# Row turns and router logits between the output products of a hybrid encoder's mixer, and output weights split into the attention's buffers

## The diff under test

The turn of a row group and its logits are taken out of the sequence at the tile's end. Turn and logits of groups 0 to 2 stand between the output products of later groups; those of group 3 stand in the next tile's first head pair, ahead of chunks 9 and 12 of its projections (the turn's banks are then 6 and 2). That first pair leaves the loop and has a table of attention steps of its own. VectorE's order is changed: the first halves of two groups' residuals come ahead of their norms, and the last two of the four token splits (`x_low`) come behind the norms of groups 0 and 1. Two output weights (1 and 2) are split in the last merge block into the attention's `o_hi` and `o_lo`, and the first two weights of the next tile are both split ahead of its first projection.

```diff
+FIRST_AT = {"scores": (4, 15, 25, 35), "norm": (10, 20, 30, 40), "turn": (13, 24, 34, 44), "values": (16, 26, 36, 48)}
+TURN_AT, LOGITS_AT = 9, 12
+def attention_schedule(first):
+    steps = FIRST_AT if first else STEP_AT
...
+        if first and chunk in (TURN_AT, LOGITS_AT):
+            yield ("turn rows", "logits")[chunk == LOGITS_AT], 0
...
+TURN_BANK = [(3, 4), (3, 4), (3, 4), (6, 2)]
+LOG_BANK = [5, 5, 5, 2]
...
-        out_hi = [w_hi[:, 0, :], w_hi[:, 1, :]] + [o_hi[:, j * D:(j + 1) * D] for j in range(2)] \
+        out_hi = [w_hi[:, 0, :]] + [o_hi[:, j * D:(j + 1) * D] for j in range(2)] + [w_hi[:, 1, :]] \
...
@@ vector
+                def out_low(j):
+                    dve.wait_ge(w_hi_ok, n1 + j + 1)
+                    dve.wait_ge(w_used, n1)
+                    dve.tensor_tensor(out_lo[j], raw_out(j)[0], out_hi[j].bitcast(F32), ALU.subtract)\
+                       .then_inc(w_lo_ok, 1)
...
+                    if last:
+                        out_low(1)
+                        out_low(2)
...
                 if t < NT - 1:
-                    x_low(t)
+                    x_low(t, (0, 1))
...
-                for s in range(2):
-                    for half in range(2):
-                        residual(s, half, half + 1)
-                    moments(s)
-                    norm(s)
+                residual(0, 0, 1)
+                residual(1, 0, 1)
+                residual(0, 1, 2)
+                moments(0)
+                norm(0)
+                residual(1, 1, 2)
                 offset(0)
+                moments(1)
+                norm(1)
+                copy_turned(t, 0)
+                offset(1)
+                if t < NT - 1:
+                    x_low(t, (2, 3))
                 residual(2, 0, 3)
-                offset(1)
                 residual(2, 1, 4)
                 moments(2)
                 norm(2)
+                copy_turned(t, 1)
+                offset(2)
+                residual(3, 0)
                 if t < NT - 1:
-                    dve.wait_ge(w_hi_ok, n0 + N_TILE + 1)
-                    dve.tensor_tensor(w_lo[:, 0, :], w_raw[:, 0, :], w_hi[:, 0, :].bitcast(F32), ALU.subtract)\
-                       .then_inc(w_lo_ok, 1)
-                copy_turned(0)
-                residual(3, 0)
-                offset(2)
+                    for j in range(2):
+                        dve.wait_ge(w_hi_ok, n0 + N_TILE + 1 + j)
+                        dve.tensor_tensor(w_lo[:, j, :], w_raw[:, j, :], w_hi[:, j, :].bitcast(F32), ALU.subtract)\
+                           .then_inc(w_lo_ok, 1)
+                copy_turned(t, 2)
                 residual(3, 1)
-                copy_turned(1)
                 moments(3)
                 norm(3)
-                copy_turned(2)
                 offset(3)
-                copy_turned(3)
+            copy_turned(NT - 1, SUB_T - 1)
...
@@ tensor
+                        elif step == "turn rows":
+                            turn(t - 1, SUB_T - 1)
+                        elif step == "logits":
+                            route_logits(t - 1, SUB_T - 1)
...
+                pair(0, t > 0)
+                with pe.Fori(1, HP) as p:
+                    pair(p, False)
...
                 out_product((0, 1), 0)
                 out_product((0, 1), 1)
                 out_product((2,), 0)
+                turn(t, 0)
                 out_product((2,), 1)
+                route_logits(t, 0)
+                turn(t, 1)
                 out_product((3,), 0)
-                turn(0)
+                route_logits(t, 1)
+                turn(t, 2)
                 out_product((3,), 1)
-                for s in range(SUB_T):
-                    route_logits(s)
-                    if s < SUB_T - 1:
-                        turn(s + 1)
+                route_logits(t, 2)
+            turn(NT - 1, SUB_T - 1)
+            route_logits(NT - 1, SUB_T - 1)
```

More of the change, by code:

```diff
@@ L405 @@
 STEP_AT = {"scores": (1, 12, 23, 34), "norm": (6, 17, 28, 39), "turn": (10, 21, 32, 44), "values": (13, 24, 35, 48)}
-def attention_schedule():
+FIRST_AT = {"scores": (4, 15, 25, 35), "norm": (10, 20, 30, 40), "turn": (13, 24, 34, 44), "values": (16, 26, 36, 48)}
+TURN_AT, LOGITS_AT = 9, 12
+def attention_schedule(first):
+    steps = FIRST_AT if first else STEP_AT
     for chunk in range(6 * KD + 1):
@@ L416, in attention_schedule @@
             for cb in range(NCB):
-                if STEP_AT[step][cb] == chunk:
+                if steps[step][cb] == chunk:
                     yield step, cb
+        if first and chunk in (TURN_AT, LOGITS_AT):
+            yield ("turn rows", "logits")[chunk == LOGITS_AT], 0
         if chunk < 6 * KD:
@@ L484, in mixer @@
         h_t = sb("h_t", [P, D])
-        out_hi = [w_hi[:, 0, :], w_hi[:, 1, :]] + [o_hi[:, j * D:(j + 1) * D] for j in range(2)] \
+        out_hi = [w_hi[:, 0, :]] + [o_hi[:, j * D:(j + 1) * D] for j in range(2)] + [w_hi[:, 1, :]] \
             + [y_hi[:, j * D:(j + 1) * D] for j in range(4)]
-        out_lo = [w_lo[:, 0, :], w_lo[:, 1, :]] + [o_lo[:, j * D:(j + 1) * D] for j in range(2)] \
+        out_lo = [w_lo[:, 0, :]] + [o_lo[:, j * D:(j + 1) * D] for j in range(2)] + [w_lo[:, 1, :]] \
             + [y_lo[:, j * D:(j + 1) * D] for j in range(4)]
@@ L543, in raw_out @@
         def raw_out(j):
-            if j % 4 < 2:
-                return w_raw[:, j % 2, :], w_in[j % 2]
-            return x_raw[:, j % 2, :], out_in[j % 2]
+            if j % 4 in (0, 3):
+                return w_raw[:, j % 4 // 3, :], w_in[j % 4 // 3]
+            return x_raw[:, j % 4 - 1, :], out_in[j % 4 - 1]
         block = ctx.enter_context(nc.Block())
@@ L577, in _ @@
                 for j in range(N_OUT):
-                    if j < 2:
-                        load(n1 + j, j, a["w_out"][j:j + 1, :, :])
+                    if j == 0:
+                        load(n1, 0, a["w_out"][0:1, :, :])
                         continue
                     dst, landed = raw_out(j)
-                    if j >= 4:
+                    if j < 3:
+                        sp.wait_ge(x_lo_ok, t * 4 + 2)
+                    elif j == 3:
+                        sp.wait_ge(w_lo_ok, n1 + 2)
+                    else:
                         sp.wait_ge(w_lo_ok, n1 + j - 1)
-                    else:
-                        sp.wait_ge(x_lo_ok, t * 4 + 2)
                     sp.dma_start(dst, a["w_out"][j:j + 1, :, :].rearrange("a p n -> p (a n)")).then_inc(landed, 16)
@@ L700, in x_high, with copy_turned, copy_logits @@
                                    x_raw[:, j % 2, :], ACT.Copy).then_inc(x_hi_ok, 1)
+            def copy_turned(t, s):
+                act.wait_ge(hturn_ok, t * SUB_T + s + 2)
+                act.activation(h_t[:, 0:512], bank[TURN_BANK[s][0]][:, :], ACT.Copy).then_inc(h_t_ok[0], 1)
+            def copy_logits(t, s):
+                c = t * SUB_T + s
+                act.wait_ge(log_ok, c + 1)
+                act.activation(logits[:, bass.ds(c * NLOG, NLOG)], bank[LOG_BANK[s]][:, 0:NLOG], ACT.Copy)\
+                   .then_inc(log_out, 1)
             high(0, 0, 0)
@@ L708, in _, with pair @@
                 n0 = t * N_TILE
-                with act.Fori(0, HP) as p:
+                def pair(p, first):
                     g = t * HP + p
@@ L721, in y_high @@
                            .then_inc(y_hi_ok, 1)
-                    for step, at in attention_schedule():
+                    for step, at in attention_schedule(first):
                         if step == "scores":
@@ L740, in _ @@
                             out_high(at)
+                        elif step == "turn rows":
+                            copy_turned(t - 1, SUB_T - 1)
+                        elif step == "logits":
+                            copy_logits(t - 1, SUB_T - 1)
                         elif step == "chunk":
@@ L743, in _ @@
                             n = n0 + p * NPAIR + grp
-                            if k == 0:
+                            if k == 0 and not (first and grp == 0):
                                 high(t, p * NPAIR + grp + 1, grp + 1)
@@ L753, in _, with out_high, merge @@
                     y_high(1)
-                with act.Fori(0, FB) as f:
+                pair(0, t > 0)
+                with act.Fori(1, HP) as p:
+                    pair(p, False)
+                n1 = n0 + N_CXB + N_MERGE
+                def out_high(j):
+                    src, landed = raw_out(j)
+                    if j % 4 in (0, 3):
+                        act.wait_ge(landed, t * W_IN_TILE * 16 + (W_IN_TILE - 2 + j // 4) * 16 + 16)
+                    else:
+                        act.wait_ge(landed, t * 32 + (j // 4) * 16 + 16)
+                    act.activation(out_hi[j], src, ACT.Copy).then_inc(w_hi_ok, 1)
+                def merge(f, last):
                     n, m = n0 + N_CXB + f * 4, t * FB + f
@@ L766, in _ @@
                     high(t, N_CXB + f * 4 + 4, 4)
+                    if last:
```

(117 more changed lines are left out.)

## The program it belongs to

```python
def _mixer(x, w_in, ..., w_out):
    proj = x @ w_in
    q, k, v, b_gate, c_gate, x_conv, g_att, g_conv = jnp.split(proj, splits, axis=-1)
    att = _neighbourhood_attention(q, k, v, rpb) @ w_att_proj
    conv = (b_gate * _short_conv(c_gate * x_conv, conv_w, conv_b)) @ w_conv_proj
    merged = jax.nn.sigmoid(g_att) * att + jax.nn.sigmoid(g_conv) * conv
    return merged @ w_out

h = _layer_norm(ALPHA * h + _mixer(h, ...), ln1_g, ln1_b)
lg = h @ w_router_group          # 4 group logits a token
le = h @ w_router_expert         # 32 expert logits a token
...                              # top-1 group, top-2 experts of it, SwiGLU
x = _layer_norm(ALPHA * h + ffn, ln2_g, ln2_b)
```

## Where the time went without the edit

| what | value |
| --- | --- |
| time before, median of 3 | 2278.73 us (2270.45 to 2282.44) |
| the profiled execution's own time | 2270.7 us |
| its span | 2268.9 us |
| TensorE matmul (PE) busy | 2082.0 us, 92% |
| weight load (PEld) busy | 1670.3 us, 74% |
| VectorE (DVE) busy | 1312.4 us, 58% |
| ScalarE (ACT) busy | 972.7 us, 43% |
| GpSimd (POOL) busy | 446.5 us, 20% |
| granted TensorE clock, mean | 0.957 |

### One profiled run, no edit

The page is one execution under the profiler, slowest core; times in us unless marked ns, Lnnn a source line. Parts: engine busy times, 40 slices in busy tenths (PEclk is TensorE's granted clock), DMA queues, the critical chain, the costliest instruction groups (busy, mean ns, idle before and its releaser), DMA issues. The chain is left out here.

```text
span 2268.9 us, 34886 instructions
## 1 busy us (share of the span) xinstructions
PE 2082.0 (92%) x10014; PEld 1670.3 (74%) x10015; DVE 1312.4 (58%) x1854; ACT 972.7 (43%) x1173; POOL 446.5 (20%) x539
## 2 busy tenths in 40 slices
PE   7999699999999999999999999669999999999980
PEld 6988477788777778877777887558777877777760
DVE  4440366533556653346665334578877758888845
ACT  3111233344324344432334443037766557767644
POOL 0000433200023320002230000211222223232324
PEclk9999899999989999999999999669999999999995
DMA  7331544422434442243343222279999989999966
GB/s 247 140 116 51 161 144 138 160 95 97 148 135 134 148 144 95 96 153 138 114 127 114 97 95 96 84 265 348 368 325 356 320 269 368 368 368 367 320 212 231
DMA packets 176911, 439.66 MB, mean 194 GB/s; under 512 B 20096, under 2 KB 21632, under 8 KB 175824
## 3 DMA queue, kind: packets, MB, share of 16 engines
q1 hardware_dynamic: 139264, 335.64, 41.2%
q0 software_dynamic: 33536, 89.12, 13.5%
q10 hardware_dynamic: 4064, 14.32, 1.6%
HBM read 391.54 MB, written 47.81 MB: 194 GB/s over the span
## 5 line engine op out<-in xcount | busy, mean ns | idle before, releaser
L1579 DVE TENSOR_TENSOR e_lo<-e_raw,e_hi 128x2048 fp32r<-128x2048 f32 x192 | 434.0, 2287 | 115.8 <-ACT e_hi L1528 108.0
L1528 ACT ACTIVATE e_hi<-e_raw 128x2048 fp32r<-128x2048 f32 x192 | 362.3, 1916 | 152.2 <-issue 67.2
L823 DVE TENSOR_TENSOR w_lo<-w_raw,w_hi 128x1024 fp32r<-128x1024 f32 (+1 forms) x169 | 197.5, 1169 | 375.8 <-ACT w_hi L693 375.4
L1020 PE MATMUL bank<-x_hi,w_hi 128*128 128x512 f32 x960 | 392.2, 409 | 12.5 <-DVE w_lo L823 11.1
L1022 PE MATMUL bank<-x_hi,w_lo 128*128 128x512 f32 x960 | 377.2, 393 | 0.0
L1021 PE MATMUL bank<-x_lo,w_hi 128*128 128x512 f32 x960 | 376.9, 393 | 0.0
L1646 PE MATMUL e_ps<-e_hi,e_x_hi 128*128 128x512 f32 x576 | 234.2, 407 | 14.8 <-DVE e_x_lo L1586 14.7
L1020 PEld LDWEIGHTS bank<-x_hi,w_hi 128*128 128x128 f32 x960 | 181.7, 189 | 82.0 <-issue 47.3
L1647 PE MATMUL e_ps<-e_lo,e_x_hi 128*128 128x512 f32 x576 | 230.5, 400 | 0.0
L1648 PE MATMUL e_ps<-e_hi,e_x_lo 128*128 128x512 f32 x576 | 230.2, 400 | 0.0
L1022 PEld LDWEIGHTS bank<-x_hi,w_lo 128*128 128x128 f32 x960 | 181.8, 189 | 39.5
(11 more groups left out here) (270 smaller groups left out, 3604.6 us busy)
## 6 DMA issues: line engine op xcount, KB each, us to landing
e_raw<-in_w_e_gate SPq DMA_DIRECT2D x64, 1024.0 KB, 12.4
e_raw<-in_w_e_up SPq DMA_DIRECT2D x64, 1024.0 KB, 15.0
e_raw<-in_w_e_down SPq DMA_DIRECT2D x64, 1024.0 KB, 15.0
w_raw<-in_w_cxb SPq DMA_DIRECT2D x72, 512.0 KB, 3.7
w_raw<-in_w_gates SPq DMA_DIRECT2D x72, 512.0 KB, 3.2
qkv_edge_w<-in_w_edge SPq DMA_DIRECT2D x8, 1024.0 KB, 6.5
val<-v_rows POOLq DMA_DIRECT2D x112, 64.0 KB, 2.6
bias<-in_score_bias POOLq DMA_DIRECT2D x16, 416.0 KB, 4.1
```

Source lines behind the costliest of these rows:

```text
L823: dve.tensor_tensor(w_lo[:, half % 2, 0:width], w_raw[:, half % 2, 0:width], w_hi[:, half % 2, 0:width].bitcast(F32), ALU.subtract).then_i ...
L1020: pe.matmul(ps, w_hi[:, half % 2, w], hi, start=start, stop=False)
L1528: act.activation(hi[:, slot, :], raw[:, slot, :], ACT.Copy).then_inc(hi_ok[part], 1)
L1579: dve.tensor_tensor(lo[:, slot, :], raw[:, slot, :], hi[:, slot, :].bitcast(F32), ALU.subtract)\
```

## Forecast, written ahead of the run

TensorE was taken to set the pace, running dry only behind the output products. 19.4 us at two boundaries plus 5.3 for early weights make 24.7, less 2 given back: 22 us, so 2257 us, range 2245 to 2270.

## Timing with the edit

Run time went down by 0.98%.

The kernel after takes 2254.24 us (median of 4 runs, 2253.35 to 2257.63) against 2274.59 us (4 runs, 2269.90 to 2282.44) for the kernel before on the same chip: a ratio of 0.9902, 95% interval 0.9875 to 0.9930, so 20.4 us between the medians. The profiled execution of after took 2257.63 us, the slowest of its four; that of before was among the fastest of its own.

The account below looks back on a forecast made before the run.

Parts of the forecast that it names:

- The step that the clock falls because of the gap: Tile boundary: the gap lowers TensorE's granted clock to 0.50, so about 5 us of the next projection run at half speed.
- The step on the boundary's sum: Gap from last output product to next projection: 7.2 us plus 2.5 us behind it, 9.7 us won at each of two boundaries.
- The step that the last group's turn and logits can hide in the next tile's first pair: Next tile's first pair: projections fill the wait for the last row group's turn and logits; part of the 9.7 us per boundary.
- The step that gave back 1 us per boundary for new waits in the next tile's first head pair: Next tile's first pair: scores behind VectorE's last offset and the turn at chunk 9 cost about 2 us in all.
- The step on the output products' waits for the low parts of two output weights (w_lo): Output products: splitting two output weights ahead of the merge's end removes their waits, 5.3 us in three.
- The step that counted nothing behind the third tile: End of third tile: no projection follows, so last norm, turn and logits stay exposed; no gain counted.
- The rival, VectorE holding TensorE for some 15 us at a boundary: First pair: VectorE's queue of norm, scores and weight splits delays TensorE, clock falls anyway, about 2290 us; slower given 0.07.

## Looking back

### Why the prediction was right in its total, and which terms were not

**The main cause.** By the medians more than half of the gain is TensorE's clock. At the end of a tile the kernel before left TensorE with transposes and 36-column products and waits of at most 0.83 us between them. TensorE was 83% busy there (4.17 of 5 us), and its granted clock fell to 0.50, the 1.2 GHz level, in the gap or at its end. Its windows at the first boundary, as far as they are not shown above:

```profile
635.00:640.00 5.00, 4.17 (x35) 3.83 (x33) 3.26 (x5) 0.80 (x2) 0.00 (x0) 1.00 0.79 307
640.00:645.00 5.00, 4.17 (x29) 3.85 (x28) 3.73 (x5) 0.80 (x2) 2.68 (x4) 0.69 0.14 32
```

With four unread 128x512 products put behind each of the last three turns of the first two tiles, which shortens no wait, the kernel before took 2264.09 us instead of 2275.55: 11.5 us (7.3 to 13.7 by the interval), against the 20.4 us of the whole change. In the trace these products held the clock at the first boundary and not at the second, so they need not have given back all of the loss. The change stands the small work between full-width products, and the clock is 1.00 in every window from 640 to 660 us. The page "TensorE: Matmul & The Clock Gate" of the Trainium skill, section "Why this matters for your kernels", advises against long idle stretches between bursts of matmuls as what drops the clock. Keeping clear of those was not enough in this trace: the clock fell without any idle stretch over 0.83 us.

**The second cause.** The other large part is the last row group, whose rows are ready only some 6 us after the last output product (640.78 to 646.67 in the changed kernel). With the changed kernel's last group put back at the tile's end it took 2273.72 us, no measurable gain over the kernel before; with TensorE's waits in that kernel filled, so that the clock held at both boundaries, 2264.88. From there to the 2254.24 us of the change are about 10.6 us (13 us by the ratios to the kernel before, 0.9960 and 0.9902, as the two were timed in different sessions). The placing of that group under the next projections brings this, less some 0.5 us a boundary by which the unread products held up the turn. The traces bear it out: from the third logits to the next projection it is 10.0 us there (639.73 to 649.74) and 1.7 us in the changed kernel, less some 3.0 us of turn and logits and 0.7 us of wait that the next pair then pays, so about 4.6 us at each of two boundaries; from the start of one tile's output products to that of the next the two traces differ by 5.5 us (401.3 and 395.8) and 4.9 us (391.9 and 386.9). The 11.5 and the 10.6 us come from different kernels and need not add up to 20.4.

**The step that the clock falls because of the gap.** The fall came where it was expected, but idle time is not all of its cause. With the gap's three inner waits filled the clock held at the first boundary; at the second it fell all the same, after 12.9 us in which TensorE had no pause and one wait of 0.68 us. What in this stretch of transposes and narrow products lowers it was not taken apart and stays open.

**The step on the boundary's sum, 9.7 us at each of two boundaries (7.2 us of waits and half clock in the gap, 2.5 us of half clock behind it).** Right at the first, too high for the second in the traced execution. The prediction took one boundary for both and did not part waits from clock. The second gap was 13.59 us at full clock where the first was 17.86 with the clock falling inside it: 2.9 us of waits in either, 4.3 us of clock in the gap at the first boundary and none at the second. Behind the gap, half clock cost about 2.7 us at the first (653.5 to 658.9 us) and 3.4 at the second (0.50 in 1055 to 1060, 0.83 in 1060 to 1065). So 9.9 and 6.3 us rather than twice 9.7. With 1.7 and 1.8 us for the early weights added, and 2.2 and 2.1 us of new waits in the next pair taken off, these make 9.4 and 6.0; measured from tile to tile were 9.9 and 6.2.

**The step that the last group's turn and logits can hide in the next tile's first pair.** Right, and by the run with that group put back (2273.72 us) the other moves without this step bring no gain that can be told.

**The step that gave back 1 us per boundary for new waits in the next tile's first head pair.** Mis-sized: that pair waits 2.2 us at the first boundary (1.5 for the normed scores, 0.7 ahead of the logits) and 2.1 us at the second (0.9 and 0.5 for the scores' path, 0.7 ahead of the logits).

**The step on the output products' waits for the low parts of two output weights (w_lo), 5.3 us in three tiles.** The waits are gone from the trace. Done alone in the kernel before, the early weights gave 3.0 us between the medians, ratio 0.9982 (0.9968 to 0.9996), an interval of 0.9 to 7.3 us that holds the 5.3.

**The step that counted nothing behind the third tile.** Right: 1.1 us won there, less than the 1.8 us that the early weights took off it. The last turn waits 4.1 us for its rows and the clock falls to 0.50.

**The rival, VectorE holding TensorE for some 15 us at a boundary.** It did not come: the longest such wait in the first pair was 1.5 us.

**The total.** Forecast 22 us and 2257 us; measured 20.4 us and 2254.24 us. The forecast's own terms add up to 22.7 us, and it started from 2278.73 us, the median of three runs, where four gave 2274.59. That it came so close is in part luck: as the traces show them, the terms (9.9 and 6.3 us at the boundaries, 5.3 for the early weights, less 4.3 given back) make 17.2 us. The two profiled executions differ by the same 17.2 us between the first output products and the last logits, and by 13.0 us in span, since the one of after lost 1.4 us ahead of the first output products and some 2.8 us behind the last logits, where the change does nothing. The 26 executions of the kernel before that ran beside the experiments range from 2270.7 us at a mean granted clock of 0.955 to 2281.9 us at 0.950, so one execution's trace gives the mechanism of a boundary but not the size of the mean loss. Of two executions the traces show that the boundary changes: the clock fell inside the first gap of the kernel before, and inside the second one (19.76 us long) of that kernel with the two early weights alone. How often it fell early at which boundary over all runs was not recorded and stays open.

### What to carry to other kernels

Where small products, transposes and short waits stand together, read the granted clock window by window and compare the durations of the same instructions on either side: the busy share (83% here) does not show the loss, and part of it lies in the full-width work behind the gap. To learn what is clock and what is wait, put unread full-width products into the waits: here that gave 11.5 us back with no wait shortened. Read the clock again with them in place: four in each wait held it at one boundary and not at the other, while 18 and four held it at both in the kernel with the last group put back. And reordering the early members of a chain brought no gain that can be told (ratio 0.9992, 0.9980 to 1.0005) while the last one still stood alone; it is that one that has to be placed under the next stage.

### What was not expected of the hardware

The clock fell without an idle stretch over 0.83 us before it, and at a different point of the same instruction sequence: inside the gap at the first boundary of the kernel before (0.97 in 640 to 642 us, 0.50 in 642 to 644), only at its end at the second (0.99 in 1050 to 1055, 0.50 in 1055 to 1060). With the waits filled it fell at the second boundary too (0.89 in 1045 to 1050, 0.50 in 1050 to 1055), behind 12.9 us in which TensorE was busy without a pause and one wait of 0.68 us. Four unread products of 0.23 us each per wait cost nothing in the gap, 13.60 us with them and 13.59 us without at full clock.
